# Six gate-and-up groups of the first feed-forward layer: from three matmuls a weight tile to two wider ones

### Which function is being tuned?

```python
def swiglu(x, w1, w3, w2):                 # w1, w3: 1024 x 2816, w2: 2816 x 1024
    return (jax.nn.silu(x @ w1) * (x @ w3)) @ w2
...
for i in range(DEPTH):                     # DEPTH = 2
    h = h + 0.5 * swiglu(rmsnorm(h, ffn1_norm[i]), ffn1_w1[i], ffn1_w3[i], ffn1_w2[i])
    hn = rmsnorm(h, mix_norm[i])
    m = s5_mixer(hn, ...) if i % 2 == 0 else stick_breaking_mixer(hn, ...)
    h = h + m
    ...
```

### What does the change do?

Groups 2 to 7 of the first feed-forward block compute gate and up in the wide form. Their results go to two bank pairs: `bank_pair`, made of the two former `bank` tensors, and `last_pair`, made of `stat` and `misc`. Per group and result ScalarE copies the half that comes from the low operand part to `squares`, VectorE adds it to the other half and multiplies by the norm row in a second operation. The down products and the other groups stay as they were. On VectorE the loop over the groups is unrolled. New semaphores, the two constants (`WIDE_FROM, WIDE_TO = 2, 8`) and the renamed argument at the other callers of `wide` are left out below.

```diff
@@ -181,9 +181,10 @@
         acc = [pairs[b // 2][:, b % 2] for b in range(NB)]
-        bank = [ctx.enter_context(nc.psum_tensor(f"bank{b}", [P, 2, T], F32)) for b in range(2)]
-        stat = ctx.enter_context(nc.psum_tensor("stat", [P, 512], F32))
-        misc = ctx.enter_context(nc.psum_tensor("misc", [P, 512], F32))
+        bank_pair = ctx.enter_context(nc.psum_tensor("bank_pair", [P, 2, 2, T], F32))
+        bank = [bank_pair[:, b] for b in range(2)]
+        last_pair = ctx.enter_context(nc.psum_tensor("last_pair", [P, 2, 2, T], F32))
+        stat, misc = (last_pair[:, b].rearrange("p a t -> p (a t)") for b in range(2))
 
...
@@ -695,8 +698,17 @@
 
+                def copy_low(g, which, n):
+                    act.wait_ge(pe_done, n)
+                    if g > WIDE_FROM:
+                        act.wait_ge((a_taken, b_taken)[which], g)
+                    act.activation(squares[:, which], (bank_pair, last_pair)[which][:, :, 1, :], ACT.Copy).then_inc(first_low_copied, 1)
+
                 def do_silu(g):
-                    act.wait_ge(a_taken, base + g + 1)
+                    if WIDE_FROM <= g < WIDE_TO:
+                        act.wait_ge(first_a_normed, g - WIDE_FROM + 1)
+                    else:
+                        act.wait_ge(a_taken, base + g + 1)
                     if st.f or not isinstance(g, int) or g:
...
@@ -734,11 +746,15 @@
                     part(n, 4, g)
+                    if WIDE_FROM <= g < WIDE_TO:
+                        copy_low(g, 0, n + 2)
                     if nxt.kind == "s5" and isinstance(g, int) and g == 1:
                         c_take(1)
                     part(n, 5, g)
                     do_silu(g)
                     part(n, 6, g)
+                    if WIDE_FROM <= g < WIDE_TO:
+                        copy_low(g, 1, n + 4)
                     if not isinstance(g, int) or g < NG - 1:
...
@@ -1185,6 +1201,25 @@
 
+                def sum_a(n, g):
+                    dve.wait_ge(pe_done, n + 1)
+                    dve.wait_ge(first_low_copied, 2 * (g - WIDE_FROM) + 1)
+                    dve.wait_ge(silu_done, base + g)
+                    dve.tensor_tensor(a_n[:, :, :], bank_pair[:, :, 0, :], squares[:, 0], ALU.add).then_inc(a_taken, 1)
+                    dve.wait_ge(a_taken, base + g + 1)
+                    dve.tensor_tensor(a_n[:, :, :], a_n[:, :, :], r_bc, ALU.mult).then_inc(first_a_normed, 1)
+
+                def sum_b(n, g):
+                    dve.wait_ge(pe_done, n + 1)
+                    dve.wait_ge(first_low_copied, 2 * (g - WIDE_FROM) + 2)
+                    dve.tensor_tensor(b_n[:, :, :], last_pair[:, :, 0, :], squares[:, 1], ALU.add).then_inc(b_taken, 1)
+                    dve.wait_ge(b_taken, base + g + 1)
+                    dve.tensor_tensor(b_n[:, :, :], b_n[:, :, :], r_bc, ALU.mult).then_inc(first_b_summed, 1)
+                    dve.wait_ge(silu_done, base + g + 1)
+                    dve.wait_ge(first_b_summed, g - WIDE_FROM + 1)
+                    dve.wait_ge(g_hi_done, base + g)
+                    dve.tensor_tensor(prod[:, :, :], silu[:, :, :], b_n[:, :, :], ALU.mult).then_inc(prod_done, 1)
+
                 def do_g_lo(g, half):
...
@@ -1214,18 +1249,16 @@
                     part(n, 4)
-                    take_a(n + 1, g)
+                    (sum_a if WIDE_FROM <= g < WIDE_TO else take_a)(n + 1, g)
                     part(n, 5)
                     if isinstance(g, int) and g == NG - 1:
                         take_b(n + 3, g)
                         part(n, 6)
                     else:
                         part(n, 6)
-                        take_b(n + 3, g)
+                        (sum_b if WIDE_FROM <= g < WIDE_TO else take_b)(n + 3, g)
                         part(n, 7)
-                with dve.Fori(1, NG - peeled(nxt)) as g:
-                    group(g)
-                for g in range(NG - peeled(nxt), NG):
+                for g in range(1, NG):
                     group(g)
...
@@ -2008,11 +2041,11 @@
 
-            def wide(h, m, wh, wl, x, first, last):
-
-                pe.matmul(pairs[h][:, m].rearrange("p i t -> p (i t)"), wh, x.rearrange("p i t -> p (i t)"), start=first,
+            def wide(pair, m, wh, wl, x, first, last):
+
+                pe.matmul(pair[:, m].rearrange("p i t -> p (i t)"), wh, x.rearrange("p i t -> p (i t)"), start=first,
                           stop=False, skip_group_check=True)
-                return pe.matmul(pairs[h][:, m, 0, :], wl, x[:, 0, :], start=False, stop=last, skip_group_check=True)
+                return pe.matmul(pair[:, m, 0, :], wl, x[:, 0, :], start=False, stop=last, skip_group_check=True)
 
...
@@ -2130,21 +2163,42 @@
 
-                def whole(g, first=False):
+                def up_wide(n, s, which):
+                    for half in range(2):
+                        slot = (s + half) % RING
+                        pe.wait_ge(lo_done, n + half + 1)
+                        for kk in range(4):
+                            k = 4 * half + kk
+                            for m in range(2):
+                                cols = slice((kk * 2 + m) * P, (kk * 2 + m + 1) * P)
+                                mm = wide((bank_pair, last_pair)[which], m, w_hi[:, slot, cols], w_lo[:, slot, cols],
+                                          op_both[:, HALF[u], k], k == 0, k == KD - 1)
+                        mm.then_inc(pe_done, 1)
+
+                def whole(g, first=False, wide=False):
                     n, s = g * 6 + (n0 - 2), n0 + 4
                     pe.wait_ge(a_taken, g + base)
-                    up(n, s, 0)
-                    pe.wait_ge(b_taken, g + base)
-                    up(n + 2, s + 2, 1)
+                    if wide:
+                        up_wide(n, s, 0)
+                        pe.wait_ge(b_taken, g + base)
+                        up_wide(n + 2, s + 2, 1)
+                    else:
+                        up(n, s, 0)
+                        pe.wait_ge(b_taken, g + base)
+                        up(n + 2, s + 2, 1)
                     if first:
                         pe.wait_ge(c_ready, 2)
                         open_acc()
                     pe.wait_ge(g_lo_done, g + base)
                     down(n + 4, s + 4, 0)
                 whole(1, True)
-                with pe.Fori(2, NG - peeled(nxt)) as g:
-                    whole(g)
-                for g in range(NG - peeled(nxt), NG):
+                pe.wait_ge(small_ready, 3)
+                pe.wait_ge(r_row_ready, v + 1)
+                pe.wait_ge(b_taken, WIDE_FROM)
+                with pe.Fori(WIDE_FROM, WIDE_TO) as g:
+                    whole(g, wide=True)
+                pe.wait_ge(b_taken, WIDE_TO)
+                for g in range(WIDE_TO, NG):
                     whole(g)
```

More of the change, by code:

```diff
@@ L245, in hybrid_trunk @@
         silu_done, prod_done = sem("silu_done"), sem("prod_done")
+        first_low_copied, first_a_normed, first_b_summed = sem("first_low_copied"), sem("first_a_normed"), sem("first_b_summed")
         g_hi_done, g_lo_done = sem("g_hi_done"), sem("g_lo_done")
@@ L306, in peeled @@
             return 3 if nxt.kind == "s5" else 1
+        WIDE_FROM, WIDE_TO = 2, 8
         PACE = [57, 59, 60, 61, 62, 63, 64]
@@ L2029, in up @@
                             cols = slice((kk * 2 + m) * P, (kk * 2 + m + 1) * P)
-                            mm = wide(h, m, w_hi[:, slot, cols], w_lo[:, slot, cols], op_both[:, HALF[u], k], k == 0, k == KD - 1)
+                            mm = wide(pairs[h], m, w_hi[:, slot, cols], w_lo[:, slot, cols], op_both[:, HALF[u], k], k == 0, k == KD - 1)
                         if kk == 3:
@@ L2071, in ffn_in_two @@
                                 cols = slice((kk * 2 + m) * P, (kk * 2 + m + 1) * P)
-                                mm = wide(h, m, w_hi[:, n % RING, cols], w_lo[:, n % RING, cols], g_all[:, f], f == 0,
+                                mm = wide(pairs[h], m, w_hi[:, n % RING, cols], w_lo[:, n % RING, cols], g_all[:, f], f == 0,
                                           f == 2 * NG - 1)
```

### What did one profiled run look like?

The page is one execution under the profiler, slowest core; times in us unless marked ns, Lnnn a source line. Parts: engine busy times, 40 slices in busy tenths (PEclk is TensorE's granted clock), DMA queues, the critical chain, the costliest instruction groups (busy, mean ns, idle before and its releaser), DMA issues.

```text
span 1068.0 us, 19079 instructions
## 1 busy us (share of the span) xinstructions
PE 1049.7 (98%) x7755; PEld 959.9 (90%) x7755; DVE 774.3 (72%) x942; ACT 606.0 (57%) x820; POOL 184.6 (17%) x198
## 2 busy tenths in 40 slices
PE   8999999999999999999999999999999999999997
PEld 8999999998898888888988888888999888888897
DVE  6778867889877767756887677566666776776566
ACT  6676655552265555544665555445677555655454
POOL 5999986400000000000000000000011000000000
PEclk9999999999999999999999999999999999999999
DMA  9766655532355666666556656666434556666662
GB/s 231 190 174 179 195 174 147 156 117 81 115 173 158 201 193 186 193 193 185 184 164 196 195 173 196 191 193 188 148 118 129 151 178 186 178 203 189 188 187 80
DMA packets 179680, 183.14 MB, mean 171 GB/s; under 512 B 16128, under 2 KB 173456, under 8 KB 179600
## 3 DMA queue, kind: packets, MB, share of 16 engines
q1 hardware_dynamic: 179456, 181.99, 57.5%
q10 hardware_dynamic: 144, 0.04, 0.0%
HBM read 180.95 MB, written 1.05 MB: 170 GB/s over the span
## 4 chain that ended last, share of the span: by engine, by line
PE 61%; DVE 10%; issue 5%; ACT 2%; DMA 1%; POOL 0%; DVEq 0%; POOLq 0%; ACTq 0%
PE acc L2013 29%; PE acc L2015 15%; DVE w_lo L1064 3%; PE bank L1651 2%; PE bank L1652 2%; PE bank L1653 2%; ACT w_hi L668 2%; PE acc L1651 2%; DMA raw<-in_ffn_w_dram 1%; PE acc L1652 1%; PE acc L1653 1%; DVE a_n L1251 0%; DVE a_n L1247 0%; DVE b_n L1472 0%; DVE prod L1474 0%
## 5 line engine op out<-in xcount | busy, mean ns | idle before, releaser
L1064 DVE TENSOR_TENSOR w_lo<-raw,w_hi 128x1024 fp32r<-128x1024 f32 x346 | 440.4, 1285 | 196.6 <-ACT w_hi L668 195.9
L668 ACT ACTIVATE w_hi<-raw 128x1024 fp32r<-128x1024 f32 x346 | 355.6, 1039 | 202.3 <-PE acc L2015 87.5
L2013 PE MATMUL acc<-op_both,w_hi 128*128 128x512 f32 x1056 | 369.1, 393 | 2.0 <-DVE w_lo L1064 1.0
L2015 PE MATMUL acc<-op_both,w_lo 128*128 128x256 f32 x1056 | 295.2, 280 | 0.0
L2013 PEld LDWEIGHTS acc<-op_both,w_hi 128*128 128x128 f32 x1056 | 198.2, 188 | 48.1 <-issue 4.5
L2015 PEld LDWEIGHTS acc<-op_both,w_lo 128*128 128x128 f32 x1056 | 198.3, 188 | 0.1
L2013 PE MATMUL acc<-g_all,w_hi 128*128 128x512 f32 x528 | 183.2, 392 | 0.0
L1651 PE MATMUL bank<-op_both,w_hi 128*128 128x256 f32 x584 | 169.1, 290 | 2.0 <-DVE op_both L1077 1.1
L1653 PE MATMUL bank<-op_both,w_hi 128*128 128x256 f32 x584 | 163.8, 280 | 0.0
L1652 PE MATMUL bank<-op_both,w_lo 128*128 128x256 f32 x584 | 163.7, 280 | 0.0
L2015 PE MATMUL acc<-g_all,w_lo 128*128 128x256 f32 x528 | 147.6, 280 | 0.0
(11 more groups left out here) (325 smaller groups left out, 1539.4 us busy)
## 6 DMA issues: line engine op xcount, KB each, us to landing
raw<-in_ffn_w_dram SPq DMA_DIRECT2D x258, 512.0 KB, 4.2
raw<-in_sb_w_qkv_dram SPq DMA_DIRECT2D x24, 512.0 KB, 3.6
raw<-in_s_w_glu_dram SPq DMA_DIRECT2D x16, 512.0 KB, 3.5
raw<-in_ple_gate_dram SPq DMA_DIRECT2D x16, 512.0 KB, 3.6
raw<-in_s_w_in_dram SPq DMA_DIRECT2D x8, 512.0 KB, 3.9
raw<-in_sb_w_o_dram SPq DMA_DIRECT2D x8, 512.0 KB, 3.6
raw<-in_ffn_w_dram SPq DMA_DIRECT2D x12, 256.0 KB, 3.4
raw<-in_ple_proj_dram SPq DMA_DIRECT2D x4, 512.0 KB, 3.5
```

The costliest lines, as they stand in the source:

```text
L668: act.activation(w_hi[:, slot, 0:width], raw[:, slot, 0:width], ACT.Copy).then_inc(hi_done, 1)
L1064: dve.tensor_tensor(w_lo[:, slot, 0:width], raw[:, slot, 0:width], w_hi[:, slot, 0:width].bitcast(F32), ALU.subtract).then_inc(lo_done, 1)
L2013: pe.matmul(pairs[h][:, m].rearrange("p i t -> p (i t)"), wh, x.rearrange("p i t -> p (i t)"), start=first, stop=False, skip_group_check=True)
L2015: return pe.matmul(pairs[h][:, m, 0, :], wl, x[:, 0, :], start=False, stop=last, skip_group_check=True)
```

### How fast was the old version?

| | |
|---|---|
| time, median of 3 | 1069.73 us |
| profiled execution | 1069.7 us, span 1068.0 us, granted clock 0.998 |
| PE / DVE / ACT / POOL busy | 1049.7 / 774.3 / 606.0 / 184.6 us |
| shares of the chain that ended last | PE 61%, DVE 10%, issue 5%, ACT 2% |
| waits from 50 to 160 us: DVE for `w_hi` of ACT | 19.3 us, 14 times |
| the same stretch: ACT for the weight DMA | 9.3 us, 8 times |
| the same stretch: PE for `w_lo` of DVE | 0.8 us, 2 times |

### What was predicted before the run?

TensorE was taken to set the pace between about 40 and 140 us; its 1.5 us gain against about 2.5 us of new waits made 1 us net loss, 1070.7 us, range 1067.6 to 1074.5.

### What happened to the run time?

The edit cost 0.52% of the run time.

The changed kernel takes 1074.62 us, median of five runs (1074.37 to 1076.29), against 1069.73 us: ratio 1.0052, interval 1.0036 to 1.0067. It is slower by about 5 us, and just outside the range of 1067.6 to 1074.5.

The account below looks back on a forecast made before the run.

Parts of the forecast that it names:

- The gain on TensorE: Groups 2 to 7, gate and up: 192 wide tiles each save 7 to 9 ns, 1.3 to 1.8 us off the path.
- about 19 of 20: VectorE's busy us of 20, from 16.5 to 17.3, after two more operations a group, about 0.68 us each with waits.
- The 1.68 us taken for a split: Time of one VectorE weight split while GpSimd works too, given as why VectorE is already busy 16.5 to 17.3 of 20.
- About 2.5 us of new waits: Between about 40 and 140 us: new waits of about 2.5 us use up TensorE's 1.5 us gain, 1 us net loss.
- The tables as a clock that does not move: GpSimd's state-space tables keep their time; ScalarE's waits for them, 1.1 and 1.8 us, grow by TensorE's 1.5 us, delaying the next split.
- The way to the other side: Ring and queues absorb VectorE's extra work, table waits stay hidden, unrolling removes present waits: 1067.4 us; faster by over 0.2% given 0.17.

### Why was the prediction right in its direction and wrong in its size?

The main cause is VectorE's time. While GpSimd builds the state-space tables, the changed kernel asks VectorE for about 18.9 us in a group for which TensorE needs about 16.7 us, and TensorE then waits for weight splits: 6.1 us between 60 and 120 us, against 0.8 us before. With the twelve added multiplications left out the kernel took 1070.3 us; with only VectorE's added work put into the old kernel it took 1073.7 us; with the copies on ScalarE left out it still took 1074.2 us. With GpSimd's tables cut to one column of sixteen the same VectorE instructions kept TensorE waiting nowhere, and the change took 1066.9 us against 1068.1 without it.

**The gain on TensorE, put at 1.3 to 1.8 us (192 tiles at 7 to 9 ns).** Borne out within the noise. With GpSimd's tables cut, when TensorE waits in neither kernel, the change saves 1.1 us (0.3 to 1.9); by the traces of the two cut kernels the last group's SiLU starts at 199.3 us with the change and at 200.9 without it. By the distance between starts a tile took 347 ns in the wide form and 352 to 357 ns in the narrow one, depending on the execution, so 5 to 10 ns a tile.

**VectorE, put at "about 19 of 20" with the two added operations at 0.68 us each.** The direction was right, and this is the step that failed: the price of an added operation was taken from one that reads PSUM. The old multiplication out of the bank took 0.68 us with GpSimd at work; the new one, from SBUF and the norm row to SBUF, takes 1.04 to 1.23 us on average in that stretch, and up to 1.54 (0.91 in the old kernel with VectorE's added work alone). The operations that were there already grew as well, the product from 0.78 to 1.32 us, its late part from 1.19 to 1.70, the split from 1.92 to 2.04. The added cost of a group is therefore about 4 us (14.8 to 18.9), 2.3 of it in the two new multiplications and 1.8 in what was there already, and not 1.5; it takes VectorE past TensorE's pace. That its busy share then measured 19.1 to 19.5 of 20, near the forecast, is luck: a group had stretched from some 17 us to between 19.3 and 20.0 us. The 1.68 us taken for a split was also low, a mean over 15 to 155 us; between 60 and 120 us it was 1.92. The Trainium skill, SBUF — State Buffer, section Who interferes with whom, has the rule: a VectorE instruction with two SBUF inputs contends with a GpSimd instruction that reads SBUF, and one with at most one SBUF input (outside the modes that use both ports) does not. This case's traces agree on which operations are stretched: 0.68 to 0.69 us for the operations with one input from PSUM, GpSimd at work or not, and 0.69 us against 1.04 to 1.70 for those with both inputs from SBUF. By how much is not constant: the product, with both inputs in SBUF, took only 0.78 us in the kernel before, beside the same GpSimd work, and why it grew to 1.32 no run here shows.

**"About 2.5 us of new waits".** Mis-sized: the new waits measured 5.3 us (6.1 less 0.8). In the profiled execution there was a second term. After the longest stop, 2.64 us, the granted clock fell to 0.71 from 64 to 68 us and 0.87 from 68 to 72 us, a mix of the full 2.4 GHz and 1.2 GHz (0.50 from 66 to 69 us; stretches of the changed kernel, columns as in the other tables of stretches: TensorE third, VectorE fifth, clock before the last two):

```profile
60.00:64.00 4.00, 1.72 (x10) 1.24 (x9) 3.91 (x3) 2.61 (x4) 3.77 (x4) 1.00 0.31 110
64.00:68.00 4.00, 3.64 (x15) 3.13 (x16) 4.00 (x4) 1.54 (x2) 3.84 (x3) 0.71 0.60 142
68.00:72.00 4.00, 4.00 (x22) 3.46 (x22) 4.00 (x3) 1.70 (x3) 3.84 (x3) 0.87 0.48 139
```

That is (0.29 + 0.13) x 4 = 1.7 us of TensorE's time, an estimate. Up to there 5.3 + 1.7 - 1.3 = 5.7 us, and the last group's SiLU starts 6.3 us later than before (207.7 against 201.4 us). Some 1.5 us come back behind it: in both kernels TensorE stands still for 2.27 us soon after, and in the profiled execution of before the clock then fell (0.79 from 208 to 216 us), in that of after it did not. So these two falls nearly cancel. A third stands at the end of the changed kernel (0.50 from 1066 us on, with 2.0 us of TensorE's work in it, about 1 us by estimate), where the kernel before had none. The difference of the spans, 4.8 us, thus comes in the main from the waits: 5.3 - 1.3 + 1 = 5.0 us. Nor do the times of the five executions follow the clock: at a mean of 0.998 the spans were 1072.6 to 1074.6 us, at 0.995 and 0.996 they were 1072.8 and 1072.9. That the clock has a part in the medians is not shown.

**The tables as a clock that does not move, ScalarE's waits for them growing.** Wrong. TensorE did not arrive early but late, so ScalarE waited for the tables 1.7 us between 30 and 205 us, where it had waited 6.9 us. The seventh placing of tables, for which it had waited 1.12 us before, has no idle time in the timeline of ScalarE in the changed kernel:

```profile
125.59 2.13 ACT L891 ACTIVATE w_state_out<-dense 64x1024 f32<-64x1024 f32 x2
```

**The way to the other side, ring and queues absorbing the extra work (1067.4 us).** It did not come. The time came near it only with GpSimd's tables cut: 1066.9 us with the change, 1068.1 us without it.

### What carries over to other kernels?

Price an added VectorE operation by where its inputs lie and by what GpSimd does at that time, and take the row of an operation with the same kinds of inputs in the same stretch: a second pass from SBUF to SBUF cost 0.9 to 1.2 us here where the pass out of PSUM cost 0.68. Even that would have given too little here, for the operations already there grew by 1.8 us a group as well; leave a margin for it. Then add up the whole in-order queue of the engine for one period and compare it with the period of the bound engine; a busy share below 1 before the change does not show whether an addition will fit. A queue that just fits on average can still be late at one place: without the two multiplications the sum was 15.7 us against 16.7, and 2.6 us of waits remained. A saving of some 7 ns a tile on TensorE is only worth its price on VectorE where VectorE has the room, as in the stretches without GpSimd.

### What did the runs show of the hardware that was not expected?

VectorE operations with one input in PSUM kept 0.68 to 0.69 us whether GpSimd was busy 95% of the time or a third of it, while those of the same size with both inputs in SBUF went from 0.69 us to as much as 1.78 us. What GpSimd does matters, and not only that it is busy: while it filled an array with a constant, reading nothing, two such operations of VectorE in the changed kernel were back at 0.69 us.

```profile
118.22 1.81 POOL L598 MEMSET within<- 128x2048 f32 x1
118.09 0.69 DVE L1217 TENSOR_TENSOR b_n<-b_n,r_row 128x512 f32<-128x512 f32 x1
118.88 0.69 DVE L1221 TENSOR_TENSOR prod<-silu,b_n 128x512 f32<-128x512 f32 x1
```

GpSimd's own share did not show the cost: it was busy 19.1 of 20 us in the old and in the changed kernel, and reached the end of its tables at 131 us in both, so what the change added fell to VectorE. GpSimd's own operations of one kind took 1.3 to 2.2 us in both kernels; whether it too loses time to VectorE no run here shows.
